# Queries and keys of five of six head pairs, projected between the groups of the attention

## The diff under test

In the projection stage only the query and key chunks of the first pair are computed; `hT` of each tile is stored in DRAM. During the attention of pair p, TensorE projects queries and keys of pair p+1 in 16 units of eight 128x512 matmuls, one after certain groups (`UNIT_AT`), from `hT` reloaded in tiles of 1 MB (two buffers) and weights loaded by GpSimd; ScalarE or VectorE moves each unit from PSUM bank 7 straight into `QT` or `KT`. The neighbourhood pairs accumulate in three PSUM banks where they had four, the rings `ET` and `PT` have three buffers where they had four, `mixst` becomes a ring of two quarters, and the gated output weights go to DRAM at the end of the projection stage and come back in the third stage. In the projection stage the loads of `x` are issued at the start of a tile, and squares, means and modulated rows are made at other points. The diff, cut to its core:

```diff
-QK_COLS = (0, 128, 256, 384, 512, 640, 1408, 1536, 1664, 1792, 1920, 2048)
-Q_SCALE = (0.125, 0.125, 0.125, 1.0, 1.0, 1.0, 0.125, 0.125, 0.125, 1.0, 1.0, 1.0)
+
+Q_COL = (0, 128, 256, 1408, 1536, 1664)
+K_COL = (384, 512, 640, 1792, 1920, 2048)
+FIRST = ((0, 1152, 256), (256, 0, 128), (384, 384, 128), (512, 768, 384), (896, 2176, 384))
+FW = 1280
...
-    qk_scr = dscr("qk_scr", [12, 128, S_], BF16)
+    qk_scr = dscr("qk_scr", [2, 128, S_], BF16)
+    hT_scr = dscr("hT_scr", [8, 128, 8 * 512], BF16)
+    wout_scr = dscr("wout_scr", [128, 8 * D_], BF16)
...
-    wout_sb = sb("wout_sb", [128, 8, D_], BF16)
     stage0 = place[0]
 
-    winb = sb("winb", [128, 8, PW], BF16)
+    winb = sb("winb", [128, 8, FW], BF16)
+    wog = sb("wog", [128, 8, D_], BF16)
...
-    cmk = sb("cmk", [128, 23 * 64], BF16)
-    ET = [sb("ET%d" % i, [128, 2, 512], BF16) for i in range(4)]
-    PT = [sb("PT%d" % i, [128, 2, 512], BF16) for i in range(4)]
-    mixst = sb("mixst", [128, S_], BF16)
+    ET = [sb("ET%d" % i, [128, 2, 512], BF16) for i in range(3)]
+    PT = [sb("PT%d" % i, [128, 2, 512], BF16) for i in range(3)]
+    mixst = [sb("mixst%d" % i, [128, 1024], BF16) for i in range(2)]
+    hTr = [sb("hTr%d" % i, [128, 8, 512], BF16) for i in range(NHT)]
+    wq = [sb("wq%d" % i, [128, 8, 256], BF16) for i in range(2)]
...
+    UNIT_AT = ([{2 + u * 14 // 5: u for u in range(16)}, {2 + u * 7 // 3: u for u in range(16)}])
+    unit_on_act = []
+    for p in range(5):
+        for gi in sorted(UNIT_AT[p // 3]):
+            unit_on_act.append(gi >= 16 if p < 3 else UNIT_AT[1][gi] % 2 == 1)
+
+    def unit_count(n):
+
+        a = sum(unit_on_act[:n + 1])
+        return a, n + 1 - a
...
@@ sync_engine: projection stage
             for tt in range(8):
-                for ci in range(12):
+                if tt + 2 < 8:
+                    load_x(tt + 2)
+                e.wait_ge(s_hT, 4 * (l * 8 + tt + 1))
+                e.dma_start(out=hT_scr[tt], in_=hTs[tt % 2][:, :, :].rearrange("p k n -> p (k n)")).then_inc(s_hst[tt % 2], 16)
+                for ci in range(2):
                     evicted(l * NP1 + tile_base(tt) + 2 + ci)
-                    e.dma_start(out=qk_scr[ci, :, tt * 512:(tt + 1) * 512], in_=qst[ci % 4][:, :]).then_inc(s_qst[ci % 4], 16)
-                    if 2 <= tt < 6 and ci in (1, 7):
-                        load_wout(2 * (tt - 2) + ci // 6)
+                    e.dma_start(out=qk_scr[ci, :, tt * 512:(tt + 1) * 512], in_=qst[ci][:, :]).then_inc(s_qst[ci], 16)
+                if 2 <= tt < 6:
+                    load_wout(2 * (tt - 2))
+                    load_wout(2 * (tt - 2) + 1)
                 for mi in range(2):
                     gl = l * NP1 + v_base(tt) + mi * 4 + 3
                     evicted(gl - 1)
                     evicted(gl)
                     e.dma_start(out=v_scr[mi, tt * 512:(tt + 1) * 512, :].rearrange("(s p) f -> p s f", p=128), in_=vst[mi][:, :, :]).then_inc(s_vst[mi], 16)
                 if tt > 0:
-                    store_pool(tt - 1, tile_base(tt) + 24)
-                if tt + 2 < 8:
-                    load_x(tt + 2)
+                    store_pool(tt - 1, tile_base(tt) + 14)
             store_pool(7, tile_base(8) + 2)
-            for i in range(4):
-                e.wait_ge(s_qst[i], 16 * 24 * (l + 1))
+            e.wait_ge(s_wout, 8 * (l + 1))
+            e.dma_start(out=wout_scr, in_=wog[:, :, :].rearrange("p k n -> p (k n)")).then_inc(s_wog, 16)
+            e.wait_ge(s_wog, 16 * (l + 1))
             for i in range(2):
+                e.wait_ge(s_qst[i], 16 * 8 * (l + 1))
+                e.wait_ge(s_hst[i], 16 * 4 * (l + 1))
                 e.wait_ge(s_vst[i], 16 * 8 * (l + 1))
                 e.wait_ge(s_pst[i], 16 * 8 * (l + 1))
...
@@ sync_engine: attention
-            def load_qk(p):
-                qi, ki = (p, 3 + p) if p < 3 else (3 + p, 6 + p)
-                if p >= 2:
-                    e.wait_ge(s_sc, l * NG + PAIR_BASE[p - 1])
-                e.dma_start(out=QT[p % 2][:, :], in_=qk_scr[qi]).then_inc(s_qk[p % 2], 16)
-                e.dma_start(out=KT[p % 2][:, :], in_=qk_scr[ki]).then_inc(s_qk[p % 2], 16)
+            def load_h(n):
+
+                N = l * 40 + n
+                if N >= NHT:
+                    e.wait_ge(s_qp, 2 * (N - NHT + 1))
+                e.dma_start(out=hTr[N % NHT][:, :, :], in_=hT_scr[n % 8].rearrange("p (k n) -> p k n", k=8)).then_inc(s_hr[N % NHT], 16)
...
+                if p < 4:
+                    load_h((p + 1) * 8 + 2)
                 e.wait_ge(s_rec, P + 1)
                 e.dma_start(out=rec_scr[sl].rearrange("h (s w) -> (h s) w", w=64), in_=Rc[:, :]).then_inc(s_ro, 16)
+                if p < 4:
+                    load_h((p + 1) * 8 + 3)
...
             for p in range(6):
                 if p > 0:
                     bounce(p - 1)
-                    if p + 1 < 6:
-                        load_qk(p + 1)
                 if p < 3:
-                    for bi in range(3):
-                        e.wait_ge(s_pv, l * NG + PAIR_BASE[p] + 16 * (bi + 1))
-                        if p < 2:
-                            load_v(p + 1, bi)
-                        else:
-                            load_vc(bi)
-                        if bi == 1 and p > 0:
-                            store_mix(p - 1)
-                else:
-                    store_mix(p - 1)
+                    e.wait_ge(s_pv, l * NG + PAIR_BASE[p] + 16)
+                    if p < 2:
+                        load_v(p + 1, 0)
+                    else:
+                        load_vc(0)
+                if p < 5:
+                    for n in range(4, 7):
+                        load_h(p * 8 + n)
+                        if p == 0:
+                            load_rp(n - 2)
+                if p > 0:
+                    store_mix(p - 1, (0, 1))
+                if p < 3:
+                    e.wait_ge(s_pv, l * NG + PAIR_BASE[p] + 32)
+                    if p < 2:
+                        load_v(p + 1, 1)
+                    else:
+                        load_vc(1)
+                if p == 0:
+                    load_rp(5)
+                if p < 5:
+                    load_h(p * 8 + 7)
+                if p > 0:
+                    store_mix(p - 1, (2, 3))
+                if p < 4:
+                    load_h(p * 8 + 8)
+                    load_h(p * 8 + 9)
+                if p < 3:
+                    e.wait_ge(s_pv, l * NG + PAIR_BASE[p] + 48)
+                    if p < 2:
+                        load_v(p + 1, 2)
+                    else:
+                        load_vc(2)
             bounce(5)
-            store_mix(5)
-            e.wait_ge(s_mxo, 16 * 24 * (l + 1))
+            store_mix(5, range(4))
...
@@ sync_engine: output projection
             load_x3(0)
+            e.dma_start(out=wout_sb[:, :, :], in_=wout_scr.rearrange("p (k n) -> p k n", k=8)).then_inc(s_woi, 16)
...
@@ tensor_engine: projection stage
-                for ci in range(12):
-                    if tt == 0 and ci == 6:
-                        e.wait_ge(s_win[l][1], (128, 16)[l])
+                for ci in range(2):
                     bank_free(g)
                     for k in range(8):
-                        mm = e.matmul(pb[2 + g % 6], lhsT=winb[:, k, QK_COLS[ci]:QK_COLS[ci] + 128], rhs=hT[:, k, :], start=(k == 0), stop=(k == 7))
+                        mm = e.matmul(pb[2 + g % 6], lhsT=winb[:, k, 256 + ci * 128:384 + ci * 128], rhs=hT[:, k, :], start=(k == 0), stop=(k == 7))
                     mm.then_inc(s_p1, 1)
...
@@ tensor_engine: attention
-                    if opens and n < 2:
+                    if opens and n == 0:
                         e.wait_ge(s_sgA, 17 * 3 * (l + 1))
                         e.wait_ge(s_sgD, 36 * 3 * (l + 1))
-                    if opens and n >= 2:
-                        e.wait_ge(s_cD, l * 24 + n - 1)
-                        e.wait_ge(s_cO, l * 24 + n - 1)
-                    bo, bd = pb[4 + 2 * (n % 2)], pb[5 + 2 * (n % 2)]
+                    if opens and n >= 1:
+                        e.wait_ge(s_cD, l * 24 + n - (1 if n % 3 else 0))
+                        e.wait_ge(s_cO, l * 24 + n)
+                    bo, bd = pb[4 + (2 * n) % 3], pb[4 + (2 * n + 1) % 3]
...
+            def pair_step(p, u):
+
+                n = p * 16 + u
+                N = l * 40 + p * 8 + u // 2
+                if u == 0:
+                    e.wait_ge(s_wq[p % 2], 32 * ((0, 3)[l] if p % 2 == 0 else (0, 2)[l]) + 32 * (p // 2 + 1))
+                if u % 2 == 0:
+                    e.wait_ge(s_hr[N % NHT], 16 * (N // NHT + 1))
+                if n > 0:
+                    na, nd = unit_count(n - 1)
+                    if unit_on_act[n - 1]:
+                        e.wait_ge(s_qeA, l * unit_count(79)[0] + na)
+                    else:
+                        e.wait_ge(s_qeD, l * unit_count(79)[1] + nd)
+                c0 = (u % 2) * 128
+                for k in range(8):
```

(126 more changed lines are left out.)

89 lines of the change are left out of this document (50 added, 39 removed).

## The program it belongs to

```python
for l in range(DEPTH):                       # 2 layers
    mod = silu(c) @ w_ada[l] + b_ada[l]
    sh1, sc1, g1, sh2, sc2, g2 = split(mod, 6)
    h = rmsnorm(x, norm_mix[l]) * (1 + sc1) + sh1        # the modulated input
    z = h @ w_in[l]                                      # 1024 -> 2560
    qa, ka, va, ub, qc, kc, vc = split(z, ...)           # 6 + 6 heads of 64; ub is 256 wide
    oa = rmsnorm(dilated_mixture_attention(qa, ka, va), norm_a_out[l])   # dilations 1, 4, 16
    ob = multiscale_pool(ub, w_pool[l], pool_scale[l])
    oc = rmsnorm(neighbourhood_attention(qc, kc, vc, rpb[l]), norm_c_out[l])
    x = x + g1 * (concat(oa, ob, oc) @ w_out[l])
    h2 = rmsnorm(x, norm_ffn[l]) * (1 + sc2) + sh2
    gate, up = split(h2 @ w_ffn_in[l], 2)
    x = x + g2 * ((silu(gate) * up) @ w_ffn_out[l])
y = rmsnorm(x, norm_final)
```

## The kernel as it stood

| | us |
|---|---|
| time, median of 3 runs (lowest) | 4139.25 (4137.52) |
| time of the profiled execution | 4121.8 |
| its span on the slowest core (core 7) | 4120.3 |
| TensorE busy | 3427.3 (83%) |
| VectorE busy | 1896.4 (46%) |
| ScalarE busy | 1343.8 (33%) |
| GpSimd busy | 555.1 (13%) |
| TensorE share of the chain that ended last | 67% |

### Profiler output for the unedited kernel

One profiled execution on the slowest core, in us unless ns is written; L12 is line 12 of the kernel. 1 busy time (PEld: TensorE's weight loads), 2 busy tenths in 40 slices (PEclk: granted clock), 3 DMA queues, 4 the chain that ended last, 5 costly groups with the idle time before them and its releaser, 6 DMA issues.

```text
span 4120.3 us, 59806 instructions; the slowest of 8 cores (4067.9 to 4120.3 us)
## 1 busy us (share of the span) xinstructions
PE 3427.3 (83%) x21152; PEld 1664.7 (40%) x21152; DVE 1896.4 (46%) x2692; ACT 1343.8 (33%) x1903; POOL 555.1 (13%) x460
## 2 busy tenths in 40 slices
PE   1767958873799999998969995887189999999998
PEld 0434534431344444444435553443034444444444
DVE  3434448774343434343324544877244444443442
ACT  0212356682122222221113334668122222222221
POOL 1764000003202353345000000000000000000000
PEclk7888976797999999999989997679599999999999
DMA  8786356547734767876334435444623443333322
GB/s 224 162 192 162 116 156 137 126 125 228 155 129 143 170 179 206 196 145 194 107 132 157 133 118 155 112 107 114 205 74 115 129 133 103 123 123 125 119 90 77
DMA packets 444657, 586.33 MB, mean 142 GB/s; under 512 B 119608, under 2 KB 377912, under 8 KB 437688
## 3 DMA queue, kind: packets, MB, share of 16 engines
q1 hardware_dynamic: 416048, 451.15, 36.5%
q0 software_dynamic: 19104, 97.78, 13.0%
q10 hardware_dynamic: 9216, 33.56, 2.0%
HBM read 544.09 MB, written 128.74 MB: 163 GB/s over the span
## 4 chain that ended last, share of the span: by engine, by line
PE 67%; DVE 10%; DMA 10%; issue 5%; ACT 5%; SPq 2%; DVEq 0%; another core or an unknown queue 0%; ACTq 0%
PE psall L865 29%; PE psall L879 14%; PE psall L689 6%; PE psall L838 5%; PE psall L699 3%; ACT ET L1017 3%; DMA xt<-x 2%; DVE acc L1338 2%; DMA adaw<-w_ada 2%; PE psall L731 2%; DVE PT L1316 1%; DVE PT L1309 1%; DMA Vd<-v_scr 1%; PE psall L764 1%; PE psall L680 1%
## 5 line engine op out<-in xcount | busy, mean ns | idle before, releaser
L865 PE MATMUL psall<-hT,wis 128*128 128x512 bf16 x5632 | 1259.8, 383 | 52.2 <-DMA wis<-wi_scr 32.6
L865 PEld LDWEIGHTS psall<-hT,wis 128*128 128x128 bf16 x5632 | 552.9, 99 | 725.6 <-issue 79.9
L879 PE MATMUL psall<-wosb,actb 128*128 128x512 bf16 x2816 | 637.6, 387 | 52.3 <-DVE actb L1439 46.9
L1439 DVE TENSOR_TENSOR actb<-psall,sil 128x512 bf16<-128x512 f32 x352 | 243.3, 691 | 937.1 <-ACT sil L1099 937.0
L1017 ACT ACTIVATE ET<-psall 128x1024 bf16<-128x1024 f32 (+3 forms) x528 | 497.6, 962 | 191.6 <-PE psall L731 119.1
L1099 ACT ACTIVATE sil<-psall 128x512 f32<-128x512 f32 x352 | 210.0, 597 | 1036.1 <-PE psall L865 1035.6
L879 PEld LDWEIGHTS psall<-wosb,actb 128*128 128x128 bf16 x2816 | 276.6, 99 | 397.4 <-issue 91.6
L689 PE MATMUL psall<-hT,winb 128*128 128x512 bf16 x1536 | 345.3, 387 | 42.6 <-ACT qst L981 36.8
L838 PE MATMUL psall<-wout_sb,mx 128*128 128x512 bf16 x1024 | 246.4, 384 | 45.4 <-DVE rsm L1391 40.2
L764 PE MATMUL psall<-PT,Vd 128*64 128x128 bf16 (+3 forms) x1536 | 202.3, 295 | 78.7 <-DVE acc L1338 37.1
L1309 DVE TENSOR_TENSOR PT<-ET,BA 128x1024 bf16<-128x1024 bf16 (+2 forms) x288 | 183.6, 637 | 136.3 <-ACT ET L1017 133.8
(11 more groups left out here) (119 smaller groups left out, 3309.4 us busy)
## 6 DMA issues: line engine op xcount, KB each, us to landing
wis<-wi_scr SPq DMA_DIRECT2D x160, 1024.0 KB, 8.0
qk_scr<-qst SPq DMA_DIRECT2D x192, 128.0 KB, 2.4
acc<-rec_scr SPq DMA_DIRECT2D x24, 1024.0 KB, 10.1
adaw<-w_ada POOLq DMA_DIRECT2D x96, 256.0 KB, 5.0
wi_scr<-w_ffn_in POOLq DMA_DIRECT2D x16, 1408.0 KB, 20.7
xt<-x SPq DMA_DIRECT2D x8, 2048.0 KB, 18.2
adaw<-w_ada POOLq DMA_DIRECT2D x32, 512.0 KB, 8.0
mx<-mix_scr SPq DMA_DIRECT2D x16, 1024.0 KB, 8.8
```

The source lines that it names most:

```text
L865: mm = e.matmul(pb[(j % 2) * 2 + gi], lhsT=wis[N % 2][:, gi, k, (j % 4) * 128:(j % 4) * 128 + 128], rhs=hT3[:, k, :], start=(k == 0), stop ...
L879: mm = e.matmul(pb[4 + g % 2], lhsT=actb[:, j, s * 128:(s + 1) * 128], rhs=wosb[:, j, nh * 512:(nh + 1) * 512], start=(j == 0), stop=(j == ...
L1439: e.tensor_tensor(out=actb[:, j, :], in0=pb[(j % 2) * 2 + 1], in1=sil[J % 2][:, :], op=ALU.mult).then_inc(s_act, 1)
```

## A guess before measuring

TensorE bounds undisturbed projection tiles; VectorE and round trips bind dilated attention. Terms: -76 - 108 + 2 x (30 + 32 + 10 + 18) = -4 us; leaning on the clock giving back more, 4110 us, range 4035 to 4195.

## Measured

Change in run time: +4.7%.

The changed kernel takes 4338.49 us (median; lowest 4321.16) beside 4138.39 us: a ratio of 1.0474, 95% interval 1.0433 to 1.0515. It is slower by 4.7%, some 200 us. The forecast was 4110 us, with a range to 4195 us.

A forecast was written before the change was run, and what follows sets the result against it.

The forecast's parts named there:

- the attention's growth: Both layers' attention: 30 us for dilated pairs, 32 us for two neighbourhood pairs, 10 us for bank, rings and reloads, per layer.
- idle TensorE time was taken as room: Attention pairs: 28 us of units mostly fill TensorE's idle time, leaving 10 us a dilated pair, 16 us a neighbourhood pair.
- One bank less, shorter rings and the reloads together: Attention of each layer: one PSUM bank less, shorter rings and 40 MB of reloaded input add an estimated 10 us.
- the slower case: Attention: clock near 0.7 in dilated groups exposes some 20 us a pair, late reloads delay neighbourhood groups; 4230 us, chance 0.18.
- the granted clock of the dilated pairs: Dilated attention: units nearly fill TensorE's idle part if the clock rises with them; 10 us a pair counted.
- A projection tile: Projection stages: without ten chunks, 17.3 us, a tile could take 23 us, probably 27 us with waits for input.
- the gain: Projection stages: 76 us saved in layer 0 and 108 us in layer 1.
- The weights' way through DRAM: Gated output weights, stored and loaded back: an estimated 9 us each, 18 us a layer.

## Looking back

### Why the prediction was wrong

**The main cause.** Moving the query and key projection of five pairs into the attention took 219 us out of the projection stages (94.3 and 124.6 us) and put 401 us into the attention (206.4 and 195.0 us). Two things make up most of the 401 us. The 16 units of each pair, eight 128x512 matmuls each, added most of their TensorE time and the waits for their reloaded input: with seven eighths of the units' matmuls and the reloads left out, the kernel took 4100.62 us instead of 4338.49 us, 238 us less, and 109 us less in the pairs of each layer. And the PSUM bank given to the units left the neighbourhood pairs with three for their sums: this alone, in the kernel before, cost 2.74%, some 113 us.

The forecast set 72 us a layer for the attention's growth, 62 us of that for the units' matmuls and 10 us for the bank, the rings and the reloads together; the pairs of a layer grew by 198 us. Two of its terms failed.

**The step that failed: idle TensorE time was taken as room.** The forecast set the units, 28 us a pair, against TensorE's idle time at full clock, and counted 10 us a dilated pair and 16 us a neighbourhood pair as exposed. With the reloads left out, the kernel with full units and the kernel with one matmul in each unit differ only in 24 us of matmuls at full clock in each pair, and these cost 13.7 us a dilated pair and 20.8 us a neighbourhood pair; for all eight matmuls that is an estimated 15.7 and 23.8 us, some 95 us a layer in place of 62 us. The neighbourhood pairs had looked as if there were room. Busy time times granted clock, a rough measure, gave 36.70 x 0.94 = 34 of 49.6 us in the first of them. But it was not filled: with three banks and no units that pair took 66.2 us (33 us spare by the same measure), and with units 96.7 us (72.93 x 0.86 = 63 us of work, 34 us spare). The idle time there is a wait for a round trip: scores, exponential on ScalarE, weighing on VectorE, values. A unit ahead of the next scores holds up that round trip. The timeline of that pair shows it: after a unit of 1.67 us ScalarE had stood idle 1.59 us for the scores behind it, and VectorE 1.93 us for ScalarE; over the kernel, VectorE's idle time before weighing in the dilated pairs rose from 136.3 to 297.9 us with the same busy time. Whether shorter blocks would hide more stays open: halves of four matmuls after two groups took 4352 us, no better than whole units, but there the waits for the units' evictions rose from 30.5 to 128.1 us and may have eaten a gain. That more groups in flight, with more PSUM for scores, would let the units hide was not tried either.

**The bank was mis-sized.** One bank less, shorter rings and the reloads together were put at 10 us a layer, without a working. The bank alone measured 52 us a layer, so this term missed by more than the units did. With four banks, two row blocks alternate; with three, a block can open only after VectorE has copied the sum of the one before, and VectorE weighs the next group first. In the kernel before with three banks TensorE waited 23 times, 51.2 us in all, in the neighbourhood pairs of one layer; its clock in the last pair fell from 1.00 to 0.74, and that pair grew from 44.0 to 64.2 us with the same matmuls. Of these 20.2 us, 8.2 us are more idle time, since the new waits took the place of shorter ones for the weighing, and 12.0 us are longer busy time at the lower clock. The Trainium skill says in "Perfetto Trace Analysis", section "Optimization Strategy" (under "Identifying Performance Opportunities"), that a gap that repeats for a stretch of the kernel can mean too little SBUF or PSUM for the next tile; the trace agrees, with these 23 waits of up to 2.9 us.

**The reloads.** They were a part of those 10 us a layer, and late ones a risk of the slower case. With the modulated input loaded for two tiles in each layer and not again, the kernel took 4280.18 us, 58 us less, 28 us in the pairs of each layer. They also stand behind the units as the next limit: with units of one matmul and reloads kept, the waits for them rose from 48.5 to 91.6 us and the kernel took 4198.93 us.

**The rings.** Three buffers in place of four, alone in the kernel before, changed the pairs of a layer by 0.3 us in 374 us; that part of the forecast was right in being small, as far as this shows.

**What stays open.** Some 23 us a layer of the growth (198 less 95 for the units, 52 for the bank and 28 for the reloads) are an estimate of what is left for the units' evictions between the other copies and the earlier inversion of the denominators; the forecast had no term for them, and they were not taken apart.

**The clock.** The forecast made the outcome hang on the granted clock of the dilated pairs: full if the units fill them, near 0.7 in its slow case of 4230 us. The clock did rise, from 0.72 to 0.95 in the second pair, and the pair still grew from 77.6 to 101.6 us. The kernel came out beyond the slow case, at 4338.49 us, without the condition of that case.

**What was right.** A projection tile was put at 23 to 27 us and the gain at 184 us; it came to 23.23 us undisturbed and 219 us, the weights' store included. The weights' way through DRAM was put at 18 us a layer; the store shows 7.65 us on the chain in layer 0, and the third stage grew by 3.5 and 13.3 us.

### What to carry to other kernels

Idle time of an engine inside a chain of round trips may not be room for other work. Before moving work there, look at what the other engines will wait for behind it, and count most of its time: here 13.7 to 20.8 us of every 24 us were paid, with two groups of lead. A PSUM bank that makes accumulation alternate is worth something at every hand-over, in waits and in the clock: count the hand-overs (24 a layer here, 2.2 us each in all) before giving it away. When two costs can stand in for each other, cut both together once, or each will look smaller than it is: here 122 and 58 us one by one, and 238 us together.

### What the runs showed of the hardware

With one PSUM bank less and nothing else changed, the granted clock of TensorE fell a good deal. In the last neighbourhood pair, 33.25 us of matmuls within 44.0 us ran at a mean of 1.00, with 17 waits of up to 0.9 us for VectorE's weighing; the same matmuls with eight waits of 2.3 us on average, one before each row block, took 45.25 us at 0.74, a mix of the levels of 2.4 and 1.2 GHz. The longer busy time made up 12.0 us of the 20.2 us by which that pair grew. In the other direction, the units' dense matmuls raised the clock of the dilated pairs: without reloads, the second one of layer 0 ran at 0.93 with full units and at 0.71 with one matmul in each unit.
